# Own rows' stage and tail of an encoder layer: another order of work, other engines for the last norms, one load cut in two

## The chip, the cores and the metric

One Trainium2 chip, eight cores, one program on all of them with different rows. The engines of a core are PE (TensorE; PEld is its weight load), DVE (VectorE), ACT (ScalarE), POOL (GpSimd) and SP (SyncE, which here only issues DMAs). The metric is the device time of the slowest core in microseconds.

## The reference, cut to what matters

One layer for a prompt of 2048 rows and 32 sample rows, width 1024, all in float32:

```python
mod = cond @ w_ada[l] + b_ada[l]            # shift, scale, gate, twice
h = (layer_norm(x) * (1.0 + sc1) + sh1)
mixed, k, v, pool_state = token_mixers(h, w_in[l], w_pool[l], pool_scale[l], layer_hist)   # u, q, k, v = h @ w_in
x = layer_norm(ALPHA * x + g1 * (mixed @ w_o[l]), ln1_g[l], ln1_b[l])
h = (layer_norm(x) * (1.0 + sc2) + sh2)
gu = h @ w_gu[l]
ff = (silu(gu[..., :D_FF]) * gu[..., D_FF:]) @ w_down[l]
x = layer_norm(ALPHA * x + g2 * ff, ln2_g[l], ln2_b[l])
```

Keys and values are needed for all rows, queries, pooling inputs (u), attention and the feed-forward part only for the rows of which a core makes the output.

## The kernel before

Every core computes keys and values for the whole prompt (four blocks of 512 rows) and everything else for its own rows: two tiles of 128 prompt rows (tile 0, tile 1) and 4 sample rows (tile 2). Products in float32 precision are made of float16 halves: a matrix is scaled by a power of two, ACT writes the high half, DVE the rest as the low half, and PE does three products.

The work ahead of the attention is written out by hand in the list `ORDER` (L361 to L408). Each engine walks through the same list and does its part of each entry, so an entry's place fixes what stands before it on every engine. Engines wait for each other by semaphores. The entries that matter here:

- `("n", i)`: DVE's norm of a row tile, with its rstd from POOL; `("t", b, k)`: PE's transposes of column k of a block, ACT's modulation of it (`modulate`, for the own rows, block 0, with L761 and L763) and, for prompt blocks, DVE's low half.
- `("p", n)`: PE's projection job n. Jobs 0 to 7 are keys and values of block 1, 8 to 11 the keys of the sample rows, 12 their values, 13 to 16 the queries, 17 to 20 u. Four banks take turns, so job n waits until job n - 4 is copied out.
- `("e", n)`: for a value job, DVE copies it out (L1203; L1209 for job 12), ACT writes the high half of a key chunk (L777), DVE its low half (L1206, behind ACT).
- `("hs")`: halves of the sample rows' inputs (`sample_high` L876, `sample_low` L1317), for jobs 8 to 12; `("ohi"/"olo", g)`: halves of the other own rows (`own_high` L868, `own_low` L1312), for jobs 13 to 20.
- `("wsq"/"wsc"/"whi"/"wlo", w, s)`: square sums, scale and halves of the query weights (w = 0) and the pool weights that make u (w = 1), in two parts s (`own_scale` L1301, `own_weights_high` L862, `own_weights_low` L1307).

PE's transposes of the own rows' last two columns stand inside job 7. Job 17 needs the low half of the first part of the pool weights and in its middle that of the second (the semaphore `v_wlo`). Behind job 17 come the first transposes of block 2 (L1789), which need the norm of the last of its four row tiles. SP loads the rows of block 2 behind the own rows' transposes and stores block 1's keys and values behind the last low half of the pool weights.

At the start, SP loads the modulation weights w_ada in pieces of 1 MB (`load_wada`, L504); PE turns the first four into the first scale (`ada_piece`, L1761), with x tiles transposed between them.

At the end, the down projection runs tile 0's last two parts behind those of tiles 1 and 2 (`DOWNS`), PE transposes each result back (`turn_back`, L2123), and `pair_residual` on DVE adds the residual (L1687) and takes statistics (L1691, L1694). POOL makes rstd (L720, L721). Tile 2 is then normalized on DVE (L1714, L1715); for tile 1 POOL makes two more scalars (L725, L726), ACT normalizes (L1083), and DVE applies gain and bias (`with_gains`, L1697, L1698); then DVE waits for tile 0's transposes, does its residual and statistics, waits for its rstd and normalizes in two halves (L1724, L1728). Each tile is stored as it is done.

Of the kernel before, what the change touches and what calls it, by code (L numbers as in the profile page):

```python
# [16 lines left out]
ALU = mybir.AluOpType  # L17
ACT = mybir.ActivationFunctionType
# [5 lines left out]
KD = D // P  # L24
# [42 lines left out]
def encoder_step(nc, x_all, x_own, cache_k, cache_v, hist, cond, w_ada, b_ada, w_in, w_pool, pool_scale,  # L67
# [3 lines left out]
    with ctx:  # L71
# [208 lines left out]
        y_xhat = sem("y_xhat")  # L280
# [91 lines left out]
        ORDER += [("t", 0, k) for k in range(4)] + [("p", 6, 0), ("e", 5, 0), ("wsc", 0, 0), ("whi", 0, 0), ("wlo", 0, 0)]  # L372
        ORDER += [("ohi", 0, 0), ("olo", 0, 0)]
        ORDER += [("t", 0, k) for k in range(4, KD)] + [("p", 7, 0), ("e", 6, 0), ("hs", 0, 0), ("e", 7, 0)]
        ORDER += [("p", n, 0) for n in range(JOBS_TO[1], V0)] + [("ohi", 1, 0), ("olo", 1, 0), ("whi", 0, 1), ("wlo", 0, 1)]
        ORDER += [("p", V0, 0), ("wsq", 1, 0), ("wsq", 1, 1), ("n", late[1], 0), ("n", late[2], 0), ("e", V0, 0), ("p", Q0, 0)]
        ORDER += [("wsc", 1, 0), ("whi", 1, 0), ("wlo", 1, 0), ("whi", 1, 1), ("wlo", 1, 1), ("n", late[3], 0)]
        ORDER += [("p", n, 0) for n in range(Q0 + 1, U0)]
# [107 lines left out]
        def _(sp):  # L486
# [17 lines left out]
            def load_wada(i):  # L504
                sp.dma_start(WADA[i].rearrange("p k n -> p (k n)"), w_ada[ADA_AT[i]]).then_inc(wada_in[i], 16)
# [141 lines left out]
        def _(pool):  # L647
# [69 lines left out]
            for i, t in enumerate(ENDS):  # L717
                n, st = OUT_TILES[t][1], stat_y[:, t]
                pool.wait_ge(y_aggr, i + 1)
                own.step(pool.tensor_tensor(st[0:n, 26:27], st[0:n, 25:26], small[0:n, 0:1], ALU.add))  # L720
                ins = pool.tensor_tensor(st[0:n, 27:28], st[0:n, 26:27], small[0:n, 1:2], ALU.pow)  # L721
                if t == 1:

                    own.step(ins)
                    own.step(pool.tensor_tensor(st[0:n, 28:29], st[0:n, 24:25], st[0:n, 27:28], ALU.mult))  # L725
                    ins = pool.tensor_tensor(st[0:n, 29:30], st[0:n, 28:29], small[0:n, 14:15], ALU.mult)  # L726
                ins.then_inc(y_rstd, 1)

        @block.scalar
        def _(act):  # L730
# [344 lines left out]
            for i, (n, cols) in enumerate(DOWNS):  # L1075
                closing = i == LAST[n]
                if closing and n + 2 < KD:
                    for half in range(2):
                        wd_high(n + 2, half)
                if i == len(DOWNS) - 1:  # L1080

                    act.wait_ge(y_rstd, 2)
                    act.activation(X1[1], X1[1], ACT.Identity, scale=stat_y[:, 1, 27:28],  # L1083
                                   bias=stat_y[:, 1, 29:30]).then_inc(y_xhat, 1)
                gated(i)
                if closing and 4 <= n + 3 < KD:
                    for half in range(2):
                        wd_norm(n + 3, half)

        @block.vector  # L1090
        def _(v):
# [217 lines left out]
            def own_low(g):  # L1309

                v.wait_ge(smp_hi, 1 + 2 * g)
                v.scalar_tensor_tensor(HOL[g][:, :, 1, 0:NU], H_OWN[:, 4 * g:4 * g + 4, 0:NU], scl[:, HS:HS + 1],  # L1312
                                       HOL[g][:, :, 0, 0:NU], ALU.mult, ALU.subtract).then_inc(smp_lo, 1)

            def sample_low():
                v.wait_ge(smp_hi, 2)
                v.scalar_tensor_tensor(smp_hl[:, :, 1, :], H_OWN[:, :, C_SMP:NC_OWN], scl[:, HS:HS + 1],  # L1317
                                       smp_hl[:, :, 0, :], ALU.mult, ALU.subtract).then_inc(smp_lo, 1)
# [377 lines left out]
            def with_gains(x):  # L1696
                step(v.tensor_tensor(x, x, LN2[0], ALU.mult))  # L1697
                return v.tensor_tensor(x, x, LN2[1], ALU.add)  # L1698

# [12 lines left out]
            x, st = X1[2][0:OWN_S, :], stat_y[0:OWN_S, 2]  # L1712
            v.wait_ge(y_rstd, 1)
            step(v.scalar_tensor_tensor(x, x, st[:, 24:25], LN2[0][0:OWN_S, :], ALU.subtract, ALU.mult))  # L1714
            v.scalar_tensor_tensor(x, x, st[:, 27:28], LN2[1][0:OWN_S, :], ALU.mult, ALU.add).then_inc(y_done[2], 1)  # L1715
            v.wait_ge(y_xhat, 1)
            with_gains(X1[1]).then_inc(y_done[1], 1)
# [3 lines left out]
            v.wait_ge(y_rstd, 3)  # L1721
            for cols in halves:
                x = X1[0][:, cols]
                own.done(v.scalar_tensor_tensor(x, x, st[:, 24:25], LN2[0][:, cols], ALU.subtract, ALU.mult))  # L1724
            for i, cols in enumerate(halves):
                v.wait_ge(dve, own.n - 1 + i)
                x = X1[0][:, cols]
                v.scalar_tensor_tensor(x, x, st[:, 27:28], LN2[1][:, cols], ALU.mult, ALU.add).then_inc(y_done[0], 1)  # L1728

        @block.tensor  # L1730
        def _(pe):
# [17 lines left out]
            def ada_piece(i, w):  # L1749
# [9 lines left out]
                for k in range(KD):  # L1759
                    at = TS * (k % 4)  # L1760
                    mm = pe.matmul(ps[at:at + TS, 3, 0:256], cond_t[:, k, w0:w0 + TS], w[:, k, :],  # L1761
                                   start=(i == i0 and k < 4), stop=(i == i1 - 1 and k >= 4))
# [30 lines left out]
            def project(p):  # L1793
# [26 lines left out]
                if b == 0:  # L1820
                    pe.wait_ge(smp_lo, 2)
# [572 lines left out]
```

## Time and profile before

| | us |
|---|---|
| median of 3 runs (613.51 to 644.63) | 613.74 |
| the profiled execution | 613.39 |
| span of its slowest core, core 6 | 611.7 |
| spans of all cores | 606.5 to 611.7 |
| PE busy | 559.1 (91% of the span) |
| DVE, ACT, POOL busy | 390.1, 313.5, 127.0 |

The profiled execution took 1.7 us more than the span of its slowest core, from its first to its last instruction. All rows of the trace are of core 6 where nothing else is said; times start with its first instruction. A row of the timeline gives the start, the duration, the engine, the line, the operation with the tiles it writes and reads, how many instructions were merged, and in brackets how long the engine had been idle before and what ended that.

### The profile page before, as it was taken

The page shows a single profiled execution, that of the slowest core. Times are in us where ns is not written, and L with a number is a line of the kernel's source. Part 1 is how long each engine was busy: PE and PEld are TensorE (multiplying, and loading weights), DVE is VectorE, ACT ScalarE, POOL GpSimd, SP SyncE. Part 2 cuts the span into 40 slices and gives each one's busy share as a digit, 9 for nine tenths or more (in the row PEclk, how much of TensorE's full clock was granted, in tenths as well). Part 3 has the DMA queues.
Part 4 walks back from the last instruction along what each step waited for, and adds up shares of the span by engine and source line. Part 5 has one row for each costly group of instructions (what it writes and reads, how often), then busy time and mean ns, then how long its engine had stood idle before and what let it go on. Part 6 is the DMA issues. An engine that isn't in the chain of part 4 may idle for free.

```text
span 611.7 us, 11752 instructions; the slowest of 8 cores (606.5 to 611.7 us)
## 1 busy us (share of the span) xinstructions
PE 559.1 (91%) x4913; PEld 369.6 (60%) x4913; DVE 390.1 (64%) x706; ACT 313.5 (51%) x415; POOL 127.0 (21%) x178
## 2 busy tenths in 40 slices
PE   0789989799999999999889999998999999999993
PEld 0444446564454445444457565558888888988893
DVE  4275565623674334316698887886977689767666
ACT  0184575541231113131377694356889898287841
POOL 2000100000100000400176755111433142610002
PEclk9999999999999999999999999999999999999997
DMA  7998612347565858412540520419667542525201
GB/s 236 323 336 273 218 28 77 100 139 233 192 200 213 268 213 248 139 51 88 190 155 2 208 70 1 133 45 329 213 244 260 179 167 70 194 93 190 96 2 71
DMA packets 21117, 99.24 MB, mean 162 GB/s; under 512 B 3072, under 2 KB 4160, under 8 KB 13512
## 3 DMA queue, kind: packets, MB, share of 16 engines
q1 hardware_dynamic: 21064, 98.48, 47.9%
q8 instruction: 39, 0.64, 0.5%
q14 instruction: 14, 0.11, 0.1%
HBM read 88.27 MB, written 10.21 MB: 161 GB/s over the span
## 4 chain that ended last, share of the span: by engine, by line
PE 47%; DVE 12%; ACT 7%; DMA 4%; issue 4%; POOL 2%; DVEq 0%; POOLq 0%; ACTq 0%
PE ps L1842 9%; PE ps L1840 7%; PE ps L2296 7%; PE ps L2260 6%; DVE work L1466 3%; PE ps L2087 3%; ACT work L958 3%; PE ps L2171 3%; DMA work<-w_ada 2%; PE ps L1761 2%; PE ps L2074 2%; PE ps L2061 2%; DVE work L1478 2%; DMA work<-w_gu 2%; PE ps L1789 1%
## 5 line engine op out<-in xcount | busy, mean ns | idle before, releaser
L2260 PE MATMUL ps<-work 128*128 128x260 f16 (+2 forms) x1296 | 120.0, 253 | 3.1 <-DVE work L1486 2.4
L2260 PEld LDWEIGHTS ps<-work 128*128 128x128 f16 x1296 | 105.2, 97 | 16.0 <-DVE work L1486 3.4
L1842 PE MATMUL ps<-work 128*128 128x512 f16 x384 | 87.6, 384 | 0.2 <-ACT work L802 0.2
L1840 PE MATMUL ps<-work 128*128 128x512 f16 x384 | 86.1, 379 | 1.7 <-DVE work L1266 1.6
L1842 PEld LDWEIGHTS ps<-work 128*128 128x128 f16 x384 | 37.5, 99 | 43.7 <-issue 1.9
L1840 PEld LDWEIGHTS ps<-work 128*128 128x128 f16 x384 | 36.5, 98 | 44.9 <-DVE work L1283 2.4
L2296 PE MATMUL ps<-work 128*128 128x132 f16 (+2 forms) x792 | 62.1, 238 | 1.0 <-DVE work L1642 0.5
L2296 PEld LDWEIGHTS ps<-work 128*128 128x128 f16 x792 | 55.7, 97 | 5.9 <-DVE work L1642 1.0
L1466 DVE SCALAR_TENSOR_TENSOR work<-work,scl 128x2048 f16<-128x2048 f32 x22 | 54.8, 2491 | 5.5 <-ACT work L958 5.4
L662 POOL TENSOR_TENSOR stat<-stat,small 128x1 f32<-128x1 f32 (+2 forms) x25 | 4.8, 191 | 227.3 <-DVE stat L1104 227.3
L948 ACT ACTIVATE work<-work 128x2048 f16<-128x2048 f32 x22 | 41.9, 1904 | 14.5 <-DMA work<-w_gu 14.5
L958 ACT ACTIVATE work<-work,scl 128x2048 f16<-128x2048 f32 x22 | 43.9, 1994 | 2.9 <-DVE inv L1460 2.9
L1761 PE MATMUL ps<-work,cond_t 128*32 128x256 f32 x384 | 28.5, 426 | 17.1 <-DMA work<-w_ada 16.4
L700 POOL TENSOR_TENSOR work<-work 128x1024 f32<-128x1024 f32 x20 | 43.6, 2182 | 2.1
L802 ACT ACTIVATE work<-ps,kbias,stat_y 128x512 f32<-128x512 f32 x16 | 12.1, 778 | 61.9 <-PE ps L1840 61.4
L1445 DVE TENSOR_TENSOR_SCAN work<-ps,carry,work 128x512 f32<-128x512 f32 x32 | 39.3, 1269 | 6.2 <-ACT ps L931 5.8
L929 ACT ACTIVATE work<-ps,z_scl 128x1024 f32<-128x1024 f32 x20 | 22.3, 1115 | 40.6 <-PE ps L2065 31.8
L756 ACT ACTIVATE work<-ps,mod_s 128x512 f16<-128x512 f32 x32 | 20.2, 689 | 42.3 <-PE ps L1789 42.3
L1100 DVE BATCH_NORM_STATS2 stat<-work 128x6 f32<-128x512 f32 (+2 forms) x25 | 17.2, 689 | 29.2 <-DMA work<-x_all 29.0
L1266 DVE SCALAR_TENSOR_TENSOR work<-ps,mod_s,work 128x512 f16<-128x512 f32 x32 | 22.4, 745 | 17.8 <-ACT work L756 17.7
L1478 DVE SCALAR_TENSOR_TENSOR work<-work,scl 128x1408 f16<-128x1408 f32 x16 | 26.9, 1709 | 7.0 <-ACT work L1013 6.9
L1761 PEld LDWEIGHTS ps<-work,cond_t 128*32 128x32 f32 x384 | 11.2, 117 | 32.4 <-issue 20.6
(267 smaller groups left out, 856.9 us busy)
## 6 DMA issues: line engine op xcount, KB each, us to landing
work<-w_ada SPq DMA_DIRECT2D x24, 1024.0 KB, 8.0
work<-w_gu SPq DMA_DIRECT2D x22, 1024.0 KB, 5.7
work<-w_down SPq DMA_DIRECT2D x8, 1408.0 KB, 9.8
work<-x_all SPq DMA_DIRECT2D x16, 512.0 KB, 8.3
work<-w_in SPq DMA_DIRECT2D x2, 2048.0 KB, 23.6
kt_out<-work SPq DMA_DIRECT2D x4, 1024.0 KB, 10.1
v_out<-work SPq DMA_DIRECT2D x4, 1024.0 KB, 11.6
work<-w_o SPq DMA_DIRECT2D x1, 4096.0 KB, 15.6
```

Of the source, the lines that this page charges most:

```text
L700: pool.tensor_tensor(AB[u % 4], AB[u % 4], row[:, :, 1:1 + BLK], ALU.mult).then_inc(prod_set, 1)
L948: act.activation(junk, graw(j), ACT.Square, accum_out=acc[:, SLAB + j:SLAB + j + 1]).then_inc(acc_set, 1)
L958: act.activation(ghl(j)[:, 0].rearrange("p w k n -> p (w k n)"), graw(j), ACT.Identity, scale=scl[:, SLAB + j:SLAB + j + 1]).then_inc(gu_h ...
L1266: v.scalar_tensor_tensor(h[:, k, 1, :], ps[:, turn_bank(blk, k), :], mod_s[:, k, 0:1], h[:, k, 0, :], ALU.mult, ALU.subtract).then_inc(a_l ...
L1445: v.tensor_tensor_scan(stick(u)[:, e, BLK - 1::-1], ps[:, 2 * (u % 2) + e, 511::-1], AB[u % 4][:, e, :], 1.0 if t == FLEX else carry[:, t, ...
L1466: v.scalar_tensor_tensor(lo, graw(j), scl[:, SLAB + j:SLAB + j + 1], hi, ALU.mult, ALU.subtract).then_inc(gu_lo, 1)
L1478: v.scalar_tensor_tensor(lo, WD[n % 3][:, P * j0:P * j1], scl[:, DOWN + n:DOWN + n + 1], hi, ALU.mult, ALU.subtract).then_inc(wd_lo, 1)
L1761: mm = pe.matmul(ps[at:at + TS, 3, 0:256], cond_t[:, k, w0:w0 + TS], w[:, k, :], start=(i == i0 and k < 4), stop=(i == i1 - 1 and k >= 4))
L1840: mm = pe.matmul(ps[:, bank, 0:BLK if b else TS], WKHL[:, wh, i, k, :], h[:, k, xh, :], **se)
L1842: mm = pe.matmul(ps[:, bank, :], h[:, k, xh, cols], WVHL[:, wh, k, :], **se)
L2260: mm = pe.matmul(ps[:, 2 * (u % 3) + w, cols], ghl(j)[:, wh, w, k, :], H2[:, k, xh, cols], start=(k == 0 and (wh, xh) == (0, 0)), stop=(k ...
L2296: mm = pe.matmul(ps[:, DOWN_BANKS[i % 4], cols], WDHL[n % 3][:, wh, j, :], HHL[:, j, xh, cols], start=(j == 0 and (wh, xh) == TERMS[0]), s ...
```

## The change

The new order of entries for the own rows and the pool weights (lines that only change number are left out):

```diff
-        ORDER += [("t", 0, k) for k in range(4)] + [("p", 6, 0), ("e", 5, 0), ("wsc", 0, 0), ("whi", 0, 0), ("wlo", 0, 0)]
-        ORDER += [("ohi", 0, 0), ("olo", 0, 0)]
-        ORDER += [("t", 0, k) for k in range(4, KD)] + [("p", 7, 0), ("e", 6, 0), ("hs", 0, 0), ("e", 7, 0)]
+        ORDER += [("t", 0, k) for k in range(4)] + [("p", 6, 0), ("e", 5, 0), ("wsc", 0, 0)]
+        ORDER += [("t", 0, k) for k in range(4, KD)] + [("p", 7, 0), ("e", 6, 0), ("hs", 0, 0)]
+        ORDER += [("whi", 0, 0), ("wlo", 0, 0), ("e", 7, 0), ("ohi", 0, 0), ("olo", 0, 0)]
         ORDER += [("p", n, 0) for n in range(JOBS_TO[1], V0)] + [("ohi", 1, 0), ("olo", 1, 0), ("whi", 0, 1), ("wlo", 0, 1)]
-        ORDER += [("p", V0, 0), ("wsq", 1, 0), ("wsq", 1, 1), ("n", late[1], 0), ("n", late[2], 0), ("e", V0, 0), ("p", Q0, 0)]
-        ORDER += [("wsc", 1, 0), ("whi", 1, 0), ("wlo", 1, 0), ("whi", 1, 1), ("wlo", 1, 1), ("n", late[3], 0)]
-        ORDER += [("p", n, 0) for n in range(Q0 + 1, U0)]
+        ORDER += [("p", V0, 0), ("wsq", 1, 0), ("wsq", 1, 1), ("n", late[1], 0), ("e", V0, 0), ("p", Q0, 0)]
+        ORDER += [("wsc", 1, 0), ("n", late[2], 0), ("whi", 1, 0), ("wlo", 1, 0), ("p", Q0 + 1, 0), ("whi", 1, 1)]
+        ORDER += [("wlo", 1, 1), ("n", late[3], 0)]
+        ORDER += [("p", n, 0) for n in range(Q0 + 2, U0)]
```

V0, Q0 and U0 are jobs 12, 13 and 17; late[1] to late[3] are the second to fourth row tile of block 2. `own_low`, `sample_low` and job 8's wait count the semaphores `smp_hi` and `smp_lo` by the new order. Piece 3 of w_ada comes in two transfers with a semaphore each, and PE waits for the second in the middle of the piece:

```diff
-                sp.dma_start(WADA[i].rearrange("p k n -> p (k n)"), w_ada[ADA_AT[i]]).then_inc(wada_in[i], 16)
+                w, n = WADA[i].rearrange("p k n -> p (k n)"), 256 * KD // (2 if i == 3 else 1)
+                sp.dma_start(w[:, 0:n], w_ada[ADA_AT[i]][:, 0:n]).then_inc(wada_in[i], 16)
+                if i == 3:
+                    sp.dma_start(w[:, n:2 * n], w_ada[ADA_AT[i]][:, n:2 * n]).then_inc(ada_rest, 16)
...
                 for k in range(KD):
+                    if (i, k) == (3, KD // 2):
+                        pe.wait_ge(ada_rest, 16)
```

In the tail POOL makes rstd alone, ACT's pass over tile 1 goes, and DVE does tiles 2 and 1 with two passes each: subtract the mean and multiply by the gain, which needs no rstd, then multiply by rstd and add the bias. Tile 0's first passes no longer wait for its rstd either:

```diff
-                if t == 1:
-
-                    own.step(ins)
-                    own.step(pool.tensor_tensor(st[0:n, 28:29], st[0:n, 24:25], st[0:n, 27:28], ALU.mult))
-                    ins = pool.tensor_tensor(st[0:n, 29:30], st[0:n, 28:29], small[0:n, 14:15], ALU.mult)
...
-                if i == len(DOWNS) - 1:
-
-                    act.wait_ge(y_rstd, 2)
-                    act.activation(X1[1], X1[1], ACT.Identity, scale=stat_y[:, 1, 27:28],
-                                   bias=stat_y[:, 1, 29:30]).then_inc(y_xhat, 1)
...
-            x, st = X1[2][0:OWN_S, :], stat_y[0:OWN_S, 2]
-            v.wait_ge(y_rstd, 1)
-            step(v.scalar_tensor_tensor(x, x, st[:, 24:25], LN2[0][0:OWN_S, :], ALU.subtract, ALU.mult))
-            v.scalar_tensor_tensor(x, x, st[:, 27:28], LN2[1][0:OWN_S, :], ALU.mult, ALU.add).then_inc(y_done[2], 1)
-            v.wait_ge(y_xhat, 1)
-            with_gains(X1[1]).then_inc(y_done[1], 1)
+            v.wait_ge(y_aggr, 2)
+            for t in ENDS[:2]:
+                n, st = OUT_TILES[t][1], stat_y[:, t]
+                x = X1[t][0:n, :]
+                own.done(v.scalar_tensor_tensor(x, x, st[0:n, 24:25], LN2[0][0:n, :], ALU.subtract, ALU.mult))
+            for i, t in enumerate(ENDS[:2]):
+                n, st = OUT_TILES[t][1], stat_y[:, t]
+                x = X1[t][0:n, :]
+                v.wait_ge(dve, own.n - 1 + i)
+                v.wait_ge(y_rstd, i + 1)
+                v.scalar_tensor_tensor(x, x, st[0:n, 27:28], LN2[1][0:n, :], ALU.mult, ALU.add).then_inc(y_done[t], 1)
             pair_residual(PAIRS - 1, ENDS[2:])
...
-            v.wait_ge(y_rstd, 3)
+            v.wait_ge(y_aggr, 3)
             for cols in halves:
                 x = X1[0][:, cols]
                 own.done(v.scalar_tensor_tensor(x, x, st[:, 24:25], LN2[0][:, cols], ALU.subtract, ALU.mult))
+            v.wait_ge(y_rstd, 3)
```

## Rows read from the trace of the kernel before

**Rows 1.** All cores: span from first to last instruction, mean granted TensorE clock.

```profile
core 3: 609.9 us, clock 0.994
core 6: 611.7 us, clock 0.992
```

**Rows 2.** Timeline of PE on core 6, own rows' stage to block 2's first transposes.

```profile
87.73 0.51 PE L1789 MATMUL ps<-ident,work 128*128 128x128 f32 x3 [1.53 <-ACT work L763]
...
88.84 4.44 PE L1842 MATMUL ps<-work 128*128 128x512 f16 x12
93.12 2.56 PE L1840 MATMUL ps<-smp_hl,work 128*128 128x32 f16 x96
...
113.57 1.73 PE L1811 MATMUL ps<-work 128*128 128x305 f16 x12 [1.80 <-ACT work L784]
...
118.93 0.33 PE L1789 MATMUL ps<-ident,work 128*128 128x128 f32 x1 [1.44 <-DVE work L1112]
```

**Rows 3.** Windows: busy us by engine (PE, PEld, DVE, ACT, POOL), granted clock, DMA.

```profile
91.00:92.00 1.00, 1.00 (x4) 0.32 (x3) 0.76 (x2) 0.59 (x1) 0.00 (x0) 0.50 1.02 418
```

**Rows 4.** Timeline of PE on core 3, the same stage.

```profile
88.13 2.75 PE L1842 MATMUL ps<-work 128*128 128x512 f16 x12
...
117.01 1.09 PE L1789 MATMUL ps<-ident,work 128*128 128x128 f32 x8 [1.44 <-DVE work L1112]
```

**Rows 5.** Timeline of ACT on core 6, the same stage.

```profile
89.08 0.61 ACT L761 ACTIVATE work<-ps,mod_t 128x286 f32<-128x286 f32 x1
...
89.83 0.75 ACT L777 ACTIVATE work<-work,k_scl 128x512 f16<-128x512 f32 x1
90.44 0.54 ACT L876 ACTIVATE smp_hl<-work,scl 128x256 f16<-128x256 f32 x1
...
109.04 3.90 ACT L862 ACTIVATE work<-work,stat_y 128x2048 f16<-128x2048 f32 x2 [4.64 <-DVE stat_y L1301]
```

**Rows 6.** Timeline of DVE on core 6, the same stage.

```profile
93.32 0.75 DVE L1203 SCALAR_TENSOR_TENSOR work<-ps,fac,work 128x512 f32<-128x512 f32 x1 [1.56 <-PE ps L1842]
...
111.07 4.61 DVE L1307 SCALAR_TENSOR_TENSOR work<-work,stat_y 128x2048 f16<-128x2048 f32 x2 [2.07 <-ACT work L862]
...
118.06 0.81 DVE L1112 TENSOR_SCALAR work<-work,stat 128x1024 f32<-128x1024 f32 x1 [0.93 <-POOL stat L663]
```

**Rows 7.** Timeline of PE on core 6 at the start: piece 3 of w_ada.

```profile
25.17 1.94 PE L1761 MATMUL ps<-work,cond_t 128*32 128x256 f32 x16
```

**Rows 8.** Timeline of PE on core 3 at the start: the same piece.

```profile
25.14 1.35 PE L1761 MATMUL ps<-work,cond_t 128*32 128x256 f32 x16 [0.21 <-DMA work<-w_ada]
```

**Rows 9.** Timeline of DVE on core 6 in the tail.

```profile
597.10 0.26 DVE L1694 BATCH_NORM_AGGREGATE stat_y<-stat_y 128x2 f32<-128x24 f32 x1
597.70 1.27 DVE L1714 SCALAR_TENSOR_TENSOR work<-work,stat_y 4x1024 f32<-4x1024 f32 x1 [0.33 <-POOL stat_y L721]
599.00 1.27 DVE L1715 SCALAR_TENSOR_TENSOR work<-work,stat_y 4x1024 f32<-4x1024 f32 x1
601.91 1.23 DVE L1697 TENSOR_TENSOR work<-work 128x1024 f32<-128x1024 f32 x1 [1.64 <-ACT work L1083]
...
604.32 0.41 DVE L1687 SCALAR_TENSOR_TENSOR work<-work,ps 128x256 f32<-128x256 f32 x1
...
606.42 1.42 DVE L1724 SCALAR_TENSOR_TENSOR work<-work,stat_y 128x512 f32<-128x512 f32 x2 [0.94 <-POOL stat_y L721]
```

**Rows 10.** Timeline of POOL on core 6 in the tail.

```profile
597.12 0.54 POOL L721 TENSOR_TENSOR stat_y<-stat_y,small 4x1 f32<-4x1 f32 x1
...
597.90 1.49 POOL L721 TENSOR_TENSOR stat_y<-stat_y,small 128x1 f32<-128x1 f32 x1
599.46 0.87 POOL L725 TENSOR_TENSOR stat_y<-stat_y 128x1 f32<-128x1 f32 x1
```

**Rows 11.** Timeline of PE on core 6: the last transposes of the program.

```profile
602.19 0.33 PE L2123 MATMUL ps<-ident,work 128*128 128x128 f32 x1 [0.49 <-ACT work L1033]
```

**Rows 12.** Waits of PE on core 6 from 140 to 260 us: total, times, longest.

```profile
PE ps L1761 <- DMA work<-w_ada: 1.7, 2, 1.3
```

More of the change, by code:

```diff
@@ L279, in encoder_step @@
         dn_mm, dn_set, dn_tr, res2_set = sem("dn_mm"), sem("dn_set"), sem("dn_tr"), sem("res2_set")
-        y_xhat = sem("y_xhat")
+        ada_rest = sem("ada_rest")
         y_aggr, y_rstd, y_done, y_stored = (sem("y_aggr"), sem("y_rstd"), [sem(f"y_done{t}") for t in range(3)],
@@ L720, in _ @@
                 own.step(pool.tensor_tensor(st[0:n, 26:27], st[0:n, 25:26], small[0:n, 0:1], ALU.add))
-                ins = pool.tensor_tensor(st[0:n, 27:28], st[0:n, 26:27], small[0:n, 1:2], ALU.pow)
-                if t == 1:
-                    own.step(ins)
-                    own.step(pool.tensor_tensor(st[0:n, 28:29], st[0:n, 24:25], st[0:n, 27:28], ALU.mult))
-                    ins = pool.tensor_tensor(st[0:n, 29:30], st[0:n, 28:29], small[0:n, 14:15], ALU.mult)
-                ins.then_inc(y_rstd, 1)
+                pool.tensor_tensor(st[0:n, 27:28], st[0:n, 26:27], small[0:n, 1:2], ALU.pow).then_inc(y_rstd, 1)
         @block.scalar
@@ L1309, in own_low @@
             def own_low(g):
-                v.wait_ge(smp_hi, 1 + 2 * g)
+                v.wait_ge(smp_hi, 2 + g)
                 v.scalar_tensor_tensor(HOL[g][:, :, 1, 0:NU], H_OWN[:, 4 * g:4 * g + 4, 0:NU], scl[:, HS:HS + 1],
@@ L1315, in sample_low @@
             def sample_low():
-                v.wait_ge(smp_hi, 2)
+                v.wait_ge(smp_hi, 1)
                 v.scalar_tensor_tensor(smp_hl[:, :, 1, :], H_OWN[:, :, C_SMP:NC_OWN], scl[:, HS:HS + 1],
@@ L1694, in pair_residual @@
                         v.bn_aggr(stat_y[0:n, t, 24:26], stat_y[0:n, t, 0:24]).then_inc(y_aggr, 1)
-            def with_gains(x):
-                step(v.tensor_tensor(x, x, LN2[0], ALU.mult))
-                return v.tensor_tensor(x, x, LN2[1], ALU.add)
             gate2(0)
@@ L1820, in project @@
                 if b == 0:
-                    pe.wait_ge(smp_lo, 2)
+                    pe.wait_ge(smp_lo, 1)
                 elif p:
```

## Prediction

> **What bounds the kernel now.** The view of all cores comes first: core 6 is the slowest, core 3 is 1.8 us shorter [rows 1], and the time is that of the slowest core. Then TensorE's order of time through the stage of the core's own rows [rows 2]. PE is the busiest engine, so its pauses are what an order of work can win back, and the reader should see three: 1.53 us before the last transposes of the own rows, ended by ACT's modulation (L763); 1.80 us before the first pool projection u0 (L1811); 1.44 us before block 2's first transposes (L1789 at 118.93), ended by DVE's norm (L1112). After the first pause twelve matmuls took 4.44 us on core 6, where core 3 took 2.75 for the same twelve [rows 2, 4]; the windows view has core 6 at a granted clock of 0.50 just then, its lower level of 1.2 GHz [rows 3]. From L1842 at 88 us to the transposes core 6 needs 118.93 - 88.84 = 30.09 us, core 3 117.01 - 88.13 = 28.88: that fall of the clock cost 1.2 us, and core 3 did not have it. Then ACT and DVE in the same stretch [rows 5, 6], the start on two cores [rows 7, 8] and the tail engine by engine [rows 9 to 11].
>
> **Own rows, first half of the edit.** Before, ACT makes the query weights' high half (about 1.95 us, half of the pair in [rows 5]) and own_high(0) between the fourth and the fifth modulated column; PE waits for that. After, all columns come first. PE's last six transposes then follow the twelve matmuls at once, at 87.73 - 1.53 = 86.2. I let three of them take 0.4 us, so ACT starts on them at 86.6; a column takes ACT 0.75 (89.08 to 89.83), two end at 88.1. Then the keys' high half, which ACT leaves after 0.61 (89.83 to 90.44), and sample_high, until 89.2; on DVE the keys' low half and sample_low follow, to about 90.0 (estimate: a 0.75 and a 0.5 behind ACT's 88.8). So the sample jobs start near 90.0, not 93.12: 3.1 us sooner, with PE waiting some 0.7.
>
> But a new wait is behind it. The last sample job, p11, reuses the bank of job 7, and DVE's copy of job 7 (e7) now stands behind the query weights' low half: high half 89.1 to 91.05 on ACT, low half 2.3 (half of the pair's 4.61) to 93.4, the copy 0.75 [rows 6] to 94.15. Queued behind e7 on DVE are both own_low and the second low half, and behind p11 on PE all that follows. The first three sample jobs are done by 92.0 (three quarters of 2.56), so PE stands for 2.2 us and p11 starts at 94.2. Before, its place was 93.12 + 1.92 = 95.0 on core 6; core 3 lies 0.71 ahead of core 6 at 88 us and had no fall, so on an undisturbed core of core 6's phase it was 93.8. p11 comes 0.8 sooner on core 6 and 0.4 later elsewhere. What hangs on it (ACT's copy of p11, own_high(1), second high half, DVE's second low half, first norm of block 2) is the same work in the same order, and shifts by that.
>
> **Own rows, second half.** From that norm to the transposes DVE sets the end. Before: norm, norm, values, scale, then a wait of 2.07 us for ACT's pool weights (L862) [rows 6], two low halves (4.61), norm, transposes. After: norm, values, scale, norm, low, low, norm. The second norm covers the wait: a norm lasts 118.87 - 115.68 = 3.2 us, ACT's high half 1.95. So 2.07 goes, and nothing takes its place: ACT's second high half ends before DVE is through with the first low half. Together the transposes come at 118.93 - 0.8 - 2.05 = 116.1 on core 6: 2.8 us; 1.6 us on a core without the fall.
>
> PE covers this with little to spare. From p12 to the last query job it needs 111.77 - 95.68 = 16.1 us (the pause of 1.80 begins at 111.77), so from 94.85 to 110.95; u0 in two parts of 1.73, the second waiting for DVE's last low half (112.9), ends at 114.7: 1.4 us before the transposes. The new pause of 2.2 us is longer than the one after which core 6's clock fell, but after the 1.80 us pause twelve matmuls ran at full pace (1.73). A fall costs nothing (cover 1.4 us against 1.2) up to 0.6 us, if it catches p11 itself, 0.64 us of work at half pace. I take 0.3. On SP the loads of block 2's rows wait for the own rows' transposes and block 1's stores for the last low half; both go out 2 to 3 us sooner, and so does what stands behind them. POOL makes the norms' rstd in the same order as before. Own stage: **-2.5 us on core 6** (bounds -1.2 with two falls, by rival 1, and -2.8).
>
> **Start.** Piece 3 in two transfers: its matmuls (L1761 at 25.17) follow the transposes without a pause on core 6 [rows 7]; on core 3 a pause of 0.21 was left [rows 8]. The bytes are the same; the second half is waited for in the middle of the piece. The second transfer is one issue more on SP, ahead of the key weights, which are queued long before they are needed. I take 0 (bounds -0.2, +0.2).
>
> **Tail.** Before, POOL makes two extra scalars (L725, L726), ACT normalizes tile 1 and DVE, after waiting 1.64 us for it, applies gain and bias (L1697, L1698) from 601.91; tile 0's last residual (L1687) starts at 604.32, though PE's last transposes end at 602.52 [rows 9, 11]. After, DVE does tiles 2 and 1 alone: four passes of 1.27 from 597.4 end at 602.5, and the residual starts at 602.55: 1.77 sooner. This needs POOL's second rstd by 601.2. Its pow took 1.49 us and the next multiplication 0.87, to 600.33, just behind the end of DVE's pass at 600.27 [rows 9, 10]: POOL gets in between DVE's passes. By that pattern it is ready at 600.4. Next, tile 0's first passes run while POOL makes its rstd, where DVE waited 0.94 us. That is worth 0.94 if POOL is not held, 0 if it is held through both passes (1.42); by the pattern above the pow ends some 0.4 us behind the last pass, so I take 0.4. Tail: **-2.2 us**, at most -2.7.
>
> The Trainium skill (SBUF — State Buffer, Who interferes with whom) says that a DVE instruction with two SBUF inputs and a GpSimd one that reads SBUF lock each other out for a whole instruction. By that rule the tail gives the 1.0 us of the third rival below; the row of 0.87 us agrees with the lock, and the row of 1.49 us shows POOL getting in at one boundary.
>
> **Sum.** 611.7 - 2.5 - 2.2 - 0 = 607.0 us for core 6; core 3 gives 609.9 - 1.3 - 2.2 = 606.4, so core 6 stays the slowest. The profiled execution took 613.39, 1.7 us more than its span: 608.7. The median of the runs shown is 613.74, 0.35 above the profiled one; I take 609.0.
>
> **Rivals.**
> 1. The new wait before p11 pulls the clock down more than once. Two falls cost PE 2.4 us against a cover of 1.4, and p11's 0.6 on DVE's chain: the own stage keeps 1.2 of 2.8 us. 610.3. For it: the pause is the longest of the stage. Against it: the pauses of 1.80 and 1.44 left full pace.
> 2. The stage ends sooner but modulation weights do not. Core 6's PE waits 1.7 us for w_ada between 140 and 260 us [rows 12]; if these landings keep their time, up to the whole 2.5 is waited away: 611.5. Against it: each of these loads is issued behind PE's own progress, so it moves along.
> 3. POOL is held through DVE's passes. Second rstd: three passes to 601.2, then the addition and a pow of 0.54, to 602.1; the last pass ends at 603.3, the residual gains 1.0 instead of 1.77, and tile 0's passes gain 0: 610.2. For it the two long POOL rows; against it that one of them ended inside a pass.
> 4. Slower than before: after p11's wait the clock stays at the lower level through p12 and the query jobs. That decides from 1.4 + 2.8 + 2.2 = 6.4 us of lost PE time on, which is 12.8 us at the lower level; all 16.7 us would give 613.7 + 10.3 = 624. Core 6 was back at full pace after one stretch of twelve matmuls, which speaks against it.
>
> **How the numbers follow.** Forecast 0.58 (609.0; its own range goes from 608.0, every term at its best, to 610.5, the own stage at -2.2 and the tail at the -1.0 of rival 3); rival 1 0.13, rival 2 0.12, rival 3 0.12, rival 4 0.03, anything else 0.02. The range 606.8 to 611.8 holds the forecast with both bounds of the tail and the start, and rivals 1 to 3; its low end lets core 6 lose 1 of its 1.7 us of waits for w_ada as well. It leaves out rival 4 and the rest. Faster by over 2% means under 601.5, far below all terms at their best (608.0): 0.01. Slower by over 2% is over 626: 0.02. Within 2%, about what a measurement of this kernel can tell from no change: 0.97.
>
> **What would show it.** Right: no pause before the own rows' last transposes; one of about 2.2 us inside the sample jobs, ended by DVE's value copy; no DVE wait for L862 before the pool weights' low half; block 2's transposes near 116 us; tile 0's last residual straight behind PE's last transposes; no change before 83 us. Wrong: p11 waiting longer than 2.2 us or a granted clock of 0.50 through the query jobs; POOL's second rstd after 601.2 on this scale; longer PE waits for w_ada than 1.7 us.

## Result and profile after

The changed kernel takes 609.41 us (median; 608.97 to 610.33), against 613.74 before: ratio 0.9933, 95% interval 0.9909 to 0.9957. Its profiled execution took 608.97 us. Two of four runs of the kernel before (644.63 and 655.40) and some of the experiments' were disturbed and enter no ratio but e10's: as far as traced, pairs of cores then ran for some 160 us at a time at a granted clock near 0.81, between the two levels, so of e1 and e10 to e13 only stages on undisturbed cores, without such a stretch, are read. The view of all cores, after:

```profile
core 0: 603.5 us, clock 0.994
...
core 5: 607.3 us, clock 0.990
```

Core 5 is now the slowest; core 6, the slowest before [rows 1], is at 603.9. Cut by PE's timelines, the two slowest cores compare so (us):

| | core 6 before | core 5 after |
|---|---|---|
| start to the first matmul of job 4 | 66.1 | 66.3 |
| own rows' stage: from there to block 2's first transposes | 52.8 | 51.2 |
| from there to the end of the last transposes | 483.6 | 482.9 |
| behind the last transposes | 9.2 | 6.9 |
| span | 611.7 | 607.3 |

So 1.7 came from the own stage and 2.3 from the tail; 0.7 came from the long middle part, where no edit lies; before, that part took from 480.3 to 483.7 from core to core, so 0.7 is within its scatter. PE's timeline of core 5 through the stage, after (PE's line numbers are 3 lower than before, DVE's in this stage 7):

```profile
90.33 1.95 PE L1837 MATMUL ps<-smp_hl,work 128*128 128x32 f16 x72 [0.73 <-DVE smp_hl L1310]
94.40 0.83 PE L1837 MATMUL ps<-smp_hl,work 128*128 128x32 f16 x24 [2.11 <-DVE work L1196]
95.16 7.93 PE L1841 MATMUL ps<-work,smp_hl 128*32 128x512 f16 x24
103.01 2.84 PE L1805 MATMUL ps<-work 128*128 128x260 f16 x24
105.69 0.19 PE L1875 MATMUL ps<-stat_y,ones_b 128*128 128x1 bf16 x2
...
113.73 3.30 PE L1808 MATMUL ps<-work 128*128 128x305 f16 x24
117.48 1.09 PE L1786 MATMUL ps<-ident,work 128*128 128x128 f32 x8 [0.45 <-DVE work L1105]
```

Set against [rows 2], the pauses of 1.53 and 1.80 are gone, and the one before the transposes shrank from 1.44 to 0.45. A short one of 0.73 stands before the first sample job, and the new long one where it was forecast: 2.11 us in front of the last sample job, ended by DVE's value copy (L1196). What follows is slow: the 24 matmuls of job 12 take 7.93 us, where before they took 5.35 on every core. The windows view of core 5 shows why:

```profile
94.00:100.00 6.00, 5.60 (x36) 2.51 (x37) 5.22 (x5) 4.74 (x4) 0.00 (x0) 0.50 0.05 18
100.00:101.00 1.00, 1.00 (x6) 0.37 (x4) 1.00 (x2) 0.91 (x3) 0.00 (x0) 0.80 0.00 0
```

The granted clock is 0.50, the lower level, through job 11 and the first 5 us of job 12. All eight cores have such a fall behind the pause, where before only cores 5 and 6 had one in this stage [rows 3]. On cores 1, 3 and 5 it lasts twice as long as on the other five. PE of core 0, one of those:

```profile
94.09 0.77 PE L1837 MATMUL ps<-smp_hl,work 128*128 128x32 f16 x24 [2.12 <-DVE work L1196]
94.79 7.00 PE L1841 MATMUL ps<-work,smp_hl 128*32 128x512 f16 x24
...
104.40 0.19 PE L1875 MATMUL ps<-stat_y,ones_b 128*128 128x1 bf16 x2
...
116.20 1.09 PE L1786 MATMUL ps<-ident,work 128*128 128x128 f32 x8 [0.46 <-DVE work L1105]
```

From job 11 to the transposes core 0 needs 116.20 - 94.09 = 22.1 us, core 5 117.48 - 94.40 = 23.1. Where the extra 1.0 us gets into the path is seen on DVE, core 5:

```profile
93.60 0.74 DVE L1196 SCALAR_TENSOR_TENSOR work<-ps,fac,work 128x512 f32<-128x512 f32 x1
...
105.93 0.16 DVE L1125 TENSOR_SCALAR small<-ps 128x1 int32<-128x1 int32 x1 [1.07 <-PE ps L1875]
...
109.63 4.61 DVE L1300 SCALAR_TENSOR_TENSOR work<-work,stat_y 128x2048 f16<-128x2048 f32 x2
...
116.61 0.81 DVE L1105 TENSOR_SCALAR work<-work,stat 128x1024 f32<-128x1024 f32 x1 [0.93 <-POOL stat L667]
```

and on DVE of core 0, the one line:

```profile
104.65 0.16 DVE L1125 TENSOR_SCALAR small<-ps 128x1 int32<-128x1 int32 x1
```

L1125 is the first step of the pool weights' scale (`own_scale`). It reads a column sum that PE makes (L1875) at the end of query job 13, behind job 12. The time from the end of that sum to L1125 is called its cover here: what PE can lose before DVE has to wait. On core 5 this sum comes so late that DVE stands 1.07 us for it; on core 0 it comes just in time (cores 2 and 6, with a short fall as well, wait 0.19). Two halves of the edit meet here: one slows job 12, the other has DVE want the scale one norm sooner. The wait of 2.07 us for the pool weights' high half [rows 6] is gone, as forecast.

Start, PE's timeline of core 5, after:

```profile
25.66 0.64 PE L1758 MATMUL ps<-work,cond_t 128*32 128x256 f32 x8 [0.51 <-DMA work<-w_ada]
26.95 0.64 PE L1758 MATMUL ps<-work,cond_t 128*32 128x256 f32 x8 [0.65 <-DMA work<-w_ada]
```

The piece is cut, but its first half is no earlier than the whole one was [rows 7, 8]. Over the eight cores the whole piece landed at 25.25 us on average; the halves land at 25.23 and 26.56, and the first key weights behind them at 27.86 instead of 27.00.

Tail, DVE's timeline of core 5, after:

```profile
595.32 2.50 DVE L1705 SCALAR_TENSOR_TENSOR work<-work,stat_y 4x1024 f32<-4x1024 f32 x2
597.75 1.27 DVE L1711 SCALAR_TENSOR_TENSOR work<-work,stat_y 4x1024 f32<-4x1024 f32 x1
599.53 1.28 DVE L1711 SCALAR_TENSOR_TENSOR work<-work,stat_y 128x1024 f32<-128x1024 f32 x1 [0.52 <-POOL stat_y L725]
600.73 0.41 DVE L1680 SCALAR_TENSOR_TENSOR work<-work,ps 128x256 f32<-128x256 f32 x1
...
601.94 1.44 DVE L1718 SCALAR_TENSOR_TENSOR work<-work,stat_y 128x512 f32<-128x512 f32 x2
603.30 1.40 DVE L1723 SCALAR_TENSOR_TENSOR work<-work,stat_y 128x512 f32<-128x512 f32 x2
```

POOL's, with the addition (L724) and the pow (L725) of tile 1's rstd, then those of tile 0:

```profile
595.56 2.31 POOL L724 TENSOR_TENSOR stat_y<-stat_y,small 128x1 f32<-128x1 f32 x1
597.95 1.48 POOL L725 TENSOR_TENSOR stat_y<-stat_y,small 128x1 f32<-128x1 f32 x1
601.99 0.19 POOL L724 TENSOR_TENSOR stat_y<-stat_y,small 128x1 f32<-128x1 f32 x1 [2.56 <-DVE stat_y L1687]
602.25 0.87 POOL L725 TENSOR_TENSOR stat_y<-stat_y,small 128x1 f32<-128x1 f32 x1
```

and PE's last transposes:

```profile
600.08 0.33 PE L2120 MATMUL ps<-ident,work 128*128 128x128 f32 x1 [0.46 <-ACT work L1031]
```

Before, the residual came 604.32 - 602.52 = 1.80 us behind the end of these transposes [rows 9, 11]; now 600.73 - 600.41 = 0.32. POOL's addition lasted through both of DVE's first passes, and the pow behind it ended 0.41 after DVE's next pass (599.43 against 599.02), so the rstd was late by 0.52. For tile 0 the pow ended at 603.12, inside the second first-pass: DVE's wait of 0.94 before [rows 9] is gone.

### The profile page after: what moved, and what is told of

It is laid out like the page before. It is cut to its first block, busy times and chain, and to the rows that moved or that the text cites. A ratio compares the mean times of both kernels' runs of the same rounds, so it can differ in the third digit from the quotient of the medians.

```text
span 607.3 us, 11753 instructions; the slowest of 8 cores (602.4 to 607.3 us)
## 1 busy us (share of the span) xinstructions
PE 558.5 (92%) x4913; PEld 369.4 (61%) x4913; DVE 390.0 (64%) x706; ACT 312.7 (51%) x414; POOL 128.1 (21%) x176
## 4 chain that ended last, share of the span: by engine, by line
PE 48%; DVE 12%; ACT 7%; issue 4%; DMA 3%; POOL 2%; DVEq 0%; ACTq 0%
PE ps L1839 10%; PE ps L1837 7%; PE ps L2293 7%; PE ps L2257 6%; DVE work L1459 3%; PE ps L2084 3%; ACT work L956 3%; PE ps L2168 3%; PE ps L1758 2%; PE ps L2071 2%; DMA work<-w_gu 2%; PE ps L2058 2%; DVE work L1471 2%; PE ps L1786 1%; DMA work<-w_ada 1%
## 5 line engine op out<-in xcount | busy, mean ns | idle before, releaser
L716 POOL TENSOR_TENSOR work<-work 128x260 f32<-128x260 f32 (+2 forms) x23 | 16.3, 708 | 69.1 <-DVE work L1648 68.8
```

## Experiments

Each ratio is to runs of the kernel before that were taken beside the experiment, not to the changed kernel. "Own stage" is the second row of the table above.

**The tail alone (e4): the kernel before with the tail's edits.**

```diff
+            v.wait_ge(y_aggr, 2)
+            for t in ENDS[:2]:
...
-                    act.activation(X1[1], X1[1], ACT.Identity, scale=stat_y[:, 1, 27:28],
```

> The kernel before with the new tail alone. Theory: the tail is worth 2.3 us by itself (from PE's last transposes to the end 7.2 us instead of 9.5), and the rest stays as before: 34.3 or 35.5 us from job 7 to block 2's first transposes, 83.2 us to job 7. The time is 611.2 to 611.5. Rival: the tail's gain depends on the earlier stages (loads or a clock that comes later); then it is under 1.5 us.

610.39 us, ratio 0.9964 (0.9953 to 0.9976). From the last transposes to the end 6.82 to 6.97 us on seven cores (7.17 on one), the own stage 51.6 or 52.8 as before. The tail's 2.3 us are its own.

**The second half of the order alone (e7): the pool weights' scale one norm sooner, nothing else.**

```diff
-        ... ("n", late[1], 0), ("n", late[2], 0), ("e", V0, 0), ("p", Q0, 0)]
+        ... ("n", late[1], 0), ("e", V0, 0), ("p", Q0, 0)]
+        ORDER += [("wsc", 1, 0), ("n", late[2], 0), ("whi", 1, 0), ...
```

> The kernel before with the second half of the new order alone: the pool weights' scale ahead of the third norm of block 2. Theory: DVE's wait of 2.07 us for the pool weights' high half goes and nothing takes its place, so from job 4 to block 2's first transposes 49.6 us on cores without a fall of the clock (51.6 before) and 50.8 with it: the whole gain of the own rows' stage comes from this half, and the first half with its pause before job 11 only costs. Time about 610 us where the kernel before has 612. Rival: the gain needs the earlier sample jobs as well; then this stretch stays over 50.5 without a fall.

611.15 us, ratio 0.9967 (0.9954 to 0.998). Own stage 49.45 us on six cores and 50.68 on the two with a fall of the clock: 2.17 less than before in either case. PE's timeline of core 6 still has the pause of 1.53:

```profile
87.79 0.51 PE L1790 MATMUL ps<-ident,work 128*128 128x128 f32 x3 [1.53 <-ACT work L764]
...
115.60 1.09 PE L1790 MATMUL ps<-ident,work 128*128 128x128 f32 x8 [1.44 <-DVE work L1113]
```

The product of these two ratios is 0.9931, the whole change's 0.9933. So the first half of the order and the cut of piece 3 together gave nothing that these intervals can tell. In the stage itself, the cores with a double fall took 51.2 us, 0.5 more than the 50.68 of this experiment: beside the second half, the first half cost the slowest cores time. The cover of the column sum is 1.5 us here (core 6: 104.08 - 102.60).

**The first half of the order alone (e10, again as e13).**

```diff
-        ... ("wsc", 0, 0), ("whi", 0, 0), ("wlo", 0, 0)]
-        ORDER += [("ohi", 0, 0), ("olo", 0, 0)]
...
+        ORDER += [("whi", 0, 0), ("wlo", 0, 0), ("e", 7, 0), ("ohi", 0, 0), ("olo", 0, 0)]
```

> Before with only the first half of the new order (sample halves and modulation ahead of the query weights, value copy behind them); pool weights, load and tail as before. Theory (the first half gains nothing by itself, its pull forward of 3 us is waited away at job 11): sample jobs start 1.8 us sooner, job 12 0.5 us later than on an undisturbed core of before; a stretch at the lower clock on all cores near 93 us; the own stage takes 52.0 to 52.6 us on every core, against 51.6 without and 52.8 with a fall before; ratio 0.999 to 1.0005. Rival (the prediction's view): the slowest core keeps a gain of 0.8 us, own stage 52.0 and ratio 0.9985. Rival (the fall of the clock costs all of itself): own stage 53 to 54 us, ratio 1.001 to 1.003.

> The first half of the order alone once more, to see whether its 636 us belongs to the kernel or to that chip and hour. Theory (the kernel's own): some cores at a granted clock of 0.81 for about 162 us from 106.5 us on, median 634 to 639 us. Rival (that chip or hour): median 611.5 to 613, own stage 52.1 us, ratio 0.999 to 1.0005.

Medians 636.79 and 673.95 us, every run disturbed. The ratio that e10 gives (1.043) rests on runs in which all eight cores have a mean clock of 0.93 to 0.95, so it is no price of the order in the stage. The stretches are not this kernel's alone: beside e13 all seven runs of the kernel before were disturbed too (median 671.32). But beside e10 none of 17 of the kernel before was (611.92), and beside e1, whose kernel has the same pause and was disturbed in five of six runs, one of 13. Whether this order makes them more frequent stays open. On the undisturbed cores (2 and 3 of e10, 2 to 5 of e13) the own stage takes 52.11 to 52.16 us, whether the fall behind the pause is short or double: 0.5 more than an undisturbed core before, 0.7 less than one with a fall. PE of core 3 of e10, with a double fall:

```profile
93.35 0.82 PE L1840 MATMUL ps<-smp_hl,work 128*128 128x32 f16 x24 [2.12 <-DVE work L1203]
94.11 7.49 PE L1844 MATMUL ps<-work,smp_hl 128*32 128x512 f16 x24
...
104.21 0.19 PE L1878 MATMUL ps<-stat_y,ones_b 128*128 128x1 bf16 x2
```

and the scale's first step on its DVE:

```profile
106.92 0.14 DVE L1132 TENSOR_SCALAR small<-ps 128x1 int32<-128x1 int32 x1
```

With the scale behind two norms, DVE comes to it 2.5 us after the column sum (104.40), even with a double fall; on core 2 of e13, whose job 12 is as slow as core 5's above (7.93), 2.1 us are left. The falls cost nothing there; they cost only beside the second half.

**Both halves of the order in the kernel before, with its old start and tail (e11).**

```diff
+        ORDER += [("whi", 0, 0), ("wlo", 0, 0), ("e", 7, 0), ("ohi", 0, 0), ("olo", 0, 0)]
...
+        ORDER += [("wsc", 1, 0), ("n", late[2], 0), ("whi", 1, 0), ("wlo", 1, 0), ("p", Q0 + 1, 0), ("whi", 1, 1)]
```

> Before with both halves of the new order and nothing else: whole piece 3, tail as before. Theory A (the long stretch at a granted clock of 0.81 that the first half alone showed from 106.5 us on comes from the pause before job 11 and the fall after it, with the old order of the pool weights behind them): a short fall near 94 us, no long stretch, own stage 50.0 to 51.2 us, ratio 0.995 to 0.998. Theory B (any kernel with the pause at job 11 can fall into it): some cores at 0.81 for about 162 us, median near 636 us, ratio 1.03 to 1.045.

The median of 673.04 is no price of the order: the kernel before beside it has 671.32. On cores 0 to 5 the own stage takes 50.06 to 50.22 us with a short fall and 50.76 and 50.95 with a double one, close to the changed kernel's (49.99 to 50.22, and 51.16 to 51.22). So it is the order that brings pause, falls and the stage's time.

**PE kept busy in the pause (e2): the changed kernel with 34 matmuls more, without use, ahead of job 11.**

```diff
+                if p == 11:
+                    for _ in range(34):
+                        pe.matmul(ps[:, 0, 0:P], ident_b[:, :], ident_b[:, :], start=True, stop=True)
```

> The changed kernel with 34 matmuls of 128 columns without use in front of job 11's wait, some 1.9 us of PE work in a pause of 2.2. Theory: the pause itself lowers the clock, and on cores 1, 3 and 5 the second stretch at 0.50 is what makes the stage 1.0 us longer. Then no granted clock of 0.50 near 95 us, and the stretch from job 7 to block 2's first transposes is 32.6 to 32.7 us on every core instead of 32.6 to 33.9; the time is about 1 us less. Rival: the clock falls because of the small matmuls or the stretches depend on something else; then 0.50 stays and so does the spread of 33.8.

609.18 us, ratio 0.9949 (0.9932 to 0.9967): no better than the changed kernel's. No core's clock falls in the stage, and job 12 takes 5.35 us on all. On cores 1 and 7 the own stage is 49.94, on core 2 50.1. But on cores 0, 3, 5 and 6 it is 51.4 to 51.5, and on core 4 50.4, since PE stands in the middle of job 11 without a wait that the profile shows; core 0:

```profile
93.27 0.56 PE L1840 MATMUL ps<-smp_hl,work 128*128 128x32 f16 x16 [0.21 <-DVE work L1196]
95.13 0.35 PE L1840 MATMUL ps<-smp_hl,work 128*128 128x32 f16 x8 [1.30 <-issue]
```

The pause is what lets the clock fall; what "issue" stands for here wasn't traced further. Without fall and without that stall 49.94 is left: the double fall costs 1.2, the short one up to 0.3, and the wait itself isn't touched.

**Without the pause (e3): the value copy ahead of the query weights' halves.** With the whole piece 3 as well (e5), with the whole piece alone (e1), and in the first half of the order alone (e12).

```diff
-        ORDER += [("whi", 0, 0), ("wlo", 0, 0), ("e", 7, 0), ("ohi", 0, 0), ("olo", 0, 0)]
+        ORDER += [("e", 7, 0), ("whi", 0, 0), ("wlo", 0, 0), ("ohi", 0, 0), ("olo", 0, 0)]
```

> The changed kernel with the values of job 7 copied out in front of the query weights' halves. Theory: the place of that copy makes the pause. Then PE has no pause before job 11, p11 runs 1.4 to 2.2 us sooner, ACT's and DVE's chain behind it too, no stretch at 0.50, and the stretch from job 7 to block 2's first transposes is about 31.3 us on every core, 1.3 us less than without the falls alone; the time is 2 to 2.5 us less than the changed kernel's. Rival: the chain on DVE is bound by the query weights' halves anyway (they come 0.7 us later here); then the pause goes but the stretch ends at 32.6 to 33.3.

605.81 us, ratio 0.9896 (0.9878 to 0.9914): clear of the kernel before. Against the changed kernel the two intervals still touch, but the stage is shorter on every core. PE of core 5, e3:

```profile
90.57 2.55 PE L1837 MATMUL ps<-smp_hl,work 128*128 128x32 f16 x96 [0.74 <-DVE smp_hl L1310]
93.58 5.35 PE L1841 MATMUL ps<-work,smp_hl 128*32 128x512 f16 x24 [0.46 <-ACT work L803]
...
101.55 0.19 PE L1875 MATMUL ps<-stat_y,ones_b 128*128 128x1 bf16 x2
...
114.88 1.09 PE L1786 MATMUL ps<-ident,work 128*128 128x128 f32 x8 [1.44 <-DVE work L1105]
```

and the scale's first step on its DVE:

```profile
103.35 0.13 DVE L1125 TENSOR_SCALAR small<-ps 128x1 int32<-128x1 int32 x1
```

The four sample jobs run in one stretch, no core's clock falls, and the own stage is 48.32 to 48.34 us on every core. Against the changed kernel that is 1.7 to 1.9 us less than with a short fall, most of it by ending DVE's wait chain, and 2.9 less than with a double one. The cover of the column sum is 103.35 - 101.74 = 1.6 us, about that of e7.

> The changed kernel with piece 3 of w_ada whole and the values of job 7 copied out in front of the query weights' halves. If both findings hold they add up: the own rows' stage from job 4 to block 2's first transposes takes 48.3 us on every core (51.2 on the slowest in the changed kernel), job 4 starts about 0.4 us sooner behind piece 2's landing, the tail stays at 6.9. Time 3.5 to 4.5 us under the changed kernel's, ratio to the kernel before near 0.989. If the whole piece is worth nothing, the ratio is that of the run with the values first alone, 0.9896, and the start behind piece 2's landing stays at 61.4 us to job 7's matmuls.

606.81 us, ratio 0.9898 (0.988 to 0.9916); own stage 48.32 on all cores. The whole piece makes no difference that these rounds can tell.

> The changed kernel with piece 3 of w_ada in one transfer again. Theory: the second transfer costs about 1.2 us on the queue. Then PE's pause in the middle of piece 3 (0.66 us on cores 1 and 5) is gone, the first key chunk lands about 4.4 us after piece 2 instead of 5.6, the stretch from the program's start to job 7 is 83.2 us in the mean of the cores instead of 83.5, and the time is 0.3 to 0.8 us less than the changed kernel's. Rival: the later landings are scatter between executions; then the start stays at 83.5 and the time does not move.

One undisturbed run, 608.33 us; no ratio. The own stage is 50.0 to 51.0 with its falls, as with the cut piece. The start to job 4 is 65.2 us on the average of the cores, against 66.2 in the changed kernel; but e9, with the cut, has 65.6 and the kernel before, without it, 65.8, so this does not tell the cut from scatter.

> Before with the first half of the new order, but job 7's value copy ahead of the query weights' halves, so that job 11 has no pause of 2.1 us. Theory (pause and fall set off the long stretch): no fall of the clock near 94 us, no stretch at 0.81, own stage 50.2 to 50.8 us on every core, ratio 0.995 to 0.998. Rival (the long stretch has to do with the chip or with the work of the query jobs, not with the pause): 630 to 640 us again.

All runs are disturbed (median 671.73, the kernel before beside it 671.32). So the stretches at 0.81 need neither the pause nor the fall behind it. On its undisturbed cores 0 and 1 the own stage takes 50.48 us, without a fall: 1.14 less than before. With the 2.17 of e7 that makes 3.31, what e3 has (51.62 - 48.32 = 3.30): put this way, the two halves add up.

**The cut of piece 3 alone (e9).**

```diff
-                sp.dma_start(WADA[i].rearrange("p k n -> p (k n)"), w_ada[ADA_AT[i]]).then_inc(wada_in[i], 16)
+                sp.dma_start(w[:, 0:n], w_ada[ADA_AT[i]][:, 0:n]).then_inc(wada_in[i], 16)
+                if i == 3:
+                    sp.dma_start(w[:, n:2 * n], w_ada[ADA_AT[i]][:, n:2 * n]).then_inc(y_xhat, 16)
...
+                    if (i, k) == (3, KD // 2):
+                        pe.wait_ge(y_xhat, 16)
```

The second half counts on `y_xhat`, a semaphore of the old tail, whose wait there goes from 1 to 17. The same cut with a semaphore of its own (e6) could not be built and has no time.

> Before with piece 3 of w_ada in two transfers, nothing else of the change. Theory (the cut costs a little at the start): the two halves land some 1.2 us apart, so the second half and all transfers queued behind it come later: first key weights some 5.6 us behind piece 2 instead of 4.9, job 7's matmuls about 0.4 us later, ratio to the kernel before 1.0005 to 1.0015. Rival (the prediction's term, nothing): same landings of the key weights, ratio 1.000. Rival (the cut gains): PE goes on with piece 3 sooner and the ratio is under 0.9995.

612.39 us, ratio 1.0004 (0.9992 to 1.0015): neither a gain nor the loss is told from nothing. The landings repeat, counted from piece 2's on the average of eight cores: the first half 2.6 us behind it (3.0 in the changed kernel), the whole piece 2.7 to 3.2 (before, e5, e1); the second half another 1.3; the first key weights 5.4 and 5.6 with the cut, 4.4 to 4.9 without. PE's timeline of core 1, e9:

```profile
25.44 0.89 PE L1766 MATMUL ps<-work,cond_t 128*32 128x256 f32 x8 [0.37 <-DMA work<-w_ada]
26.73 0.64 PE L1766 MATMUL ps<-work,cond_t 128*32 128x256 f32 x8 [0.40 <-DMA work<-w_ada]
```

**POOL before DVE (e8): DVE's first passes wait for POOL's rstd.**

```diff
-            v.wait_ge(y_aggr, 2)
+            v.wait_ge(y_rstd, 2)
...
-            v.wait_ge(y_aggr, 3)
+            v.wait_ge(y_rstd, 3)
```

> The changed kernel, but in the tail DVE's first passes wait for POOL's rstd, for tiles 2 and 1 together and for tile 0. If POOL is locked out by DVE's two-input passes, its addition for tile 1 takes 0.18 us instead of 2.31 and its pow 0.55 instead of 1.48; DVE's four passes then end about 0.5 us later than in the changed kernel and tile 0's second passes start 0.8 to 0.9 us later, so from PE's last transposes to the end 8.2 us instead of 6.85. If POOL is slow for another reason, the two durations stay.

One run, 610.82 us. From the last transposes to the end 8.13 to 8.17 us instead of 6.82 to 6.96. DVE of core 3, e8:

```profile
596.94 2.47 DVE L1705 SCALAR_TENSOR_TENSOR work<-work,stat_y 4x1024 f32<-4x1024 f32 x2 [1.11 <-POOL stat_y L725]
...
601.73 0.40 DVE L1680 SCALAR_TENSOR_TENSOR work<-work,ps 128x256 f32<-128x256 f32 x1
```

and POOL:

```profile
596.10 0.18 POOL L724 TENSOR_TENSOR stat_y<-stat_y,small 128x1 f32<-128x1 f32 x1
596.36 0.55 POOL L725 TENSOR_TENSOR stat_y<-stat_y,small 128x1 f32<-128x1 f32 x1
```

While DVE stands still POOL's pair takes 0.73 us; beside DVE's passes it took 3.87 (595.56 to 599.43). This fits POOL being held by DVE's passes. It is still cheaper to let it be held: DVE lost 0.52 to it, and loses 1.11 and 0.93 when it waits.

## Why the prediction held, and where it did not

The forecast was 609.0 (608.7 for the profiled execution), and 609.41 (608.97) was measured, inside the forecast's own range. By terms, for the slowest core: own stage -2.5, measured -1.7; start 0, measured +0.2; tail -2.2, measured -2.3; the rest 0, measured -0.7 by scatter. That the total came so close is luck in part: the scatter of the middle made up for most of what the own stage missed. The term that was mis-sized is the own stage's, by its 0.3 for the fall of the clock.

**First half of the own stage: the times were right, the clock was not.** Sample jobs near 90.0 on core 6's scale, a pause of 2.2 us in front of p11, ended by the value copy: measured 90.33 on core 5 (which runs 0.24 later), 2.11. The shift that the prediction drew from it, 0.8 sooner than a core with a fall and 0.4 later than one without, is what the first half alone shows: 0.7 and 0.5 (e10). The step that failed is the fall of the clock: "A fall costs nothing (cover 1.4 us against 1.2) up to 0.6 us", with 0.3 taken. It came on every core, double on three, and the core that sets the end paid about 1.2 (51.16 against 49.94 without a fall, e2). On the five cores with a short fall, the stage of 50.0 to 50.2 is about what the forecast gives (52.85 - 2.5 = 50.35). What was missed is the place where PE's lateness meets DVE. The prediction looked for the cover at block 2's transposes; the first to wait is DVE's scale, for the column sum in job 13. In the kernel before, on core 6, DVE came to the scale 4.7 us after that sum's end; the row of PE, then that of DVE:

```profile
103.56 0.19 PE L1878 MATMUL ps<-stat_y,ones_b 128*128 128x1 bf16 x2
```

```profile
108.42 0.14 DVE L1132 TENSOR_SCALAR small<-ps 128x1 int32<-128x1 int32 x1
```

Of these, the first half alone left 2.1 to 2.5 us behind a double fall (e13, e10). The second half moved the scale one norm forward, which leaves about 1.5 without a fall (e7, e3). A short fall, which costs job 12 1.65 us on core 0 (7.00 - 5.35), is hidden but for 0.2 at most; a double one, 2.58 on core 5, leaves the 1.07 us that DVE waits.

**Second half.** Alone, the wait of 2.07 goes and nothing takes its place: 2.17 (e7), 2.05 forecast. Beside the first half, DVE's wait for the column sum takes part of it back.

**Start.** The term was 0 with bounds of 0.2. The second half of the piece came 1.3 us after the first, which came no sooner, so PE got a wait of 0.65 inside the piece on core 5. In the time this is at most 0.9 us, by the upper end of e9's interval (1.0015).

**Tail.** The sum was right through two terms that missed in opposite ways: the residual gained 1.48 instead of 1.77, as POOL's addition was held 2.31 us and not let in between the passes; tile 0's wait gave about 0.9 instead of 0.4, since its pow ended inside the last pass. The step that failed here is that POOL's second rstd would be ready at 600.4, in time for 601.2: on that scale (core 5's tail runs 2.1 earlier) it came at 601.5, which the prediction had named as a sign of being wrong. The Trainium skill (SBUF — State Buffer, Who interferes with whom) has a DVE instruction with two SBUF inputs and a GpSimd one that reads SBUF exclude each other; the pair's 0.73 us beside an idle DVE (e8) and 3.87 beside a busy one agree. The pow of 1.48 us fits too, as it ended in DVE's idle time. But tile 0's addition (0.19) and pow (0.87) got done while DVE's first two passes over tile 0 ran, with both inputs in SBUF; there the rows don't follow the rule, and what let POOL in isn't shown.

**Rivals.** Rival 1 (more than one fall) is what happened, on three cores; it had 1.2 left of 2.8 us, 1.7 was measured. Its price was near (2.4 us of PE, 2.58 measured), its place was not: it had the loss at block 2's transposes and in job 11. Rival 2 (waits for w_ada take the gain) didn't come: PE of core 5 waits 0.3 us for w_ada between 140 and 260 us and core 6 0.9, where core 6 waited 1.7 before. Rival 3 (POOL held through all passes) came for the addition alone; the residual's gain of 1.48 lies between its 1.0 and the forecast's 1.77. Rival 4 (the clock stays low) didn't come: the query jobs take 2.84 and 8.15 us, as in e3.

## What to carry to other kernels

When a reordering moves a wait, look for the first place where the late engine's result is read, not for the end of the stage: an edit elsewhere may just have taken that place's cover. Put the copy that frees a bank ahead of work that nobody waits for yet; here one entry moved up two places gave 2.9 us on the slowest cores. An edit that brings a wait of its own (here the first half: 0.7 us gained on a core with a fall before, 0.5 lost on one without) can be worth 1.1 us once that wait is taken out.

## What was not expected of the hardware

The pause of 2.1 us let the granted clock fall to 0.50 on all eight cores, while a pause of 1.94 us before u0 in e12 left full pace (PE, core 0):

```profile
110.12 1.73 PE L1811 MATMUL ps<-work 128*128 128x305 f16 x12 [1.94 <-ACT work L784]
```

The length of the pause alone doesn't decide: behind the 1.53 us of the kernel before it fell on two cores of eight, in e4 on four. What decides, and why three cores fell for twice as long, isn't shown. The fall outlasted the pause: core 5 stayed at 0.50 for the whole window of 94 to 100 us, while PE was busy for 5.60 of these 6.00 us. A 1 MB load cut in two let its first half land hardly sooner (2.6 and 3.0 us behind the piece before it, the whole one 2.7 to 3.2) and its second 1.3 us after that. And 34 matmuls put in to fill a pause brought stalls of 1.30 to 1.45 us, ended by "issue", on four of eight cores, and one of 0.31 on a fifth.
